# Feed-forward with both halves of the tokens as one 512-column operand, the sums added on DVE, SiLU on ACT

## Chip, cores and metric

The kernel runs on one core of one Trainium2 chip. The metric is the device time of one execution in microseconds, lower is better. An execution of the kernel before takes 2291.86 us in the median of three (2290.31 to 2293.44).

## The reference

A first block (attention, a recurrent branch, memory attention and a mixture of small experts, over 256 tokens of width 1024) is followed by two layers of a second kind. In each of these, four mixer branches are gated, summed and projected, and then comes the feed-forward part, the only one that the change touches:

```
h = rms_norm(x, norm2_g)
gt, up = jnp.split(h @ w_ffn_in, 2, axis=-1)          # 256 x 1024 times 1024 x 2*2816
return x + ((jax.nn.silu(gt) * up) @ w_ffn_out)       # 256 x 2816 times 2816 x 1024
```

All is in float32. The answer must keep more bits than one pass of TensorE in its fast float format (fp32r) gives, which is why the kernel splits operands, as told below.

## The kernel before

**Precision.** A value is held as a pair: `hi`, the value rounded to fp32r, and `lo`, the rest. A product is three matmuls into the same PSUM columns: hi by hi, hi by lo, lo by hi (`mm3`, L530 to L533, weights first). So each chunk of 128 x 128 weights and 256 tokens costs three matmuls of 256 columns, and a weight load before each.

**The stream of weights.** All weight matrices are cut into units of 128 x 1024 (512 KB) and stand in one list (`stream_plan`), and all engines walk through this list in the same order. For unit n:
- SyncE's queue fetches it into one of three `raw` buffers (L2397), once the low half of unit n - 3 is done.
- ACT rounds it into one of four `unit_hi` buffers (L1042) when it has landed and PE is through with unit n - 4.
- DVE or GpSimd subtracts and writes `unit_lo` (L1547 or L2256). In the feed-forward stages DVE does all of them; GpSimd does none (`lo_count`, L264).
- PE waits for `unit_lo` and multiplies (`fm_unit`, `tm_unit`).

ACT and DVE prepare units ahead of PE: when their own programs reach the work on unit n, they call `advance`, which first issues the high or the low half of unit n + 3 (`AHEAD`). An engine executes its instructions strictly in program order, so the order written in the loops below is the order of the work.

**The feed-forward stage.** Before it the normed tokens are turned and split into `hT2`, 8 chunks of 128 x 256 tokens, high and low halves in two tensors that lie one behind the other. There are `KF` = 22 pairs of units, gt i and up i, in turn on PE (L1014 to L1016), each of 8 chunks, so 24 matmuls, into one PSUM bank (256 of its 512 columns). Seven banks take turns: three stream banks and four side banks. Per pair:
- ACT (L1516 to L1525): high half of the unit three behind gt; wait for gt's matmuls; Tanh of half of gt from the bank into `t1`; high half of the unit three behind up; wait for DVE; copy of half the result, rounded, to `hidden_hi`.
- DVE (L2225 to L2235): low half of the unit three behind gt; wait for the Tanh; (tanh + 1) x gt into `t2`, which frees gt's bank; low half of the unit three behind up; wait for up's matmuls; product with up, which frees its bank; wait for `hidden_hi`; `hidden_lo`.

Then come 22 units of `ffn_out` on PE, each 12 matmuls of 512 columns, with the tokens as weights and the unit as moving operand. They sum up in the four side banks, which must therefore be free before the first of them (L1018). ACT and DVE have only conversions of weights meanwhile, and at the end DVE adds the banks to `X`. Layer 0's gt/up stage starts at 1571.48 us, layer 1's at 2101.97 us of the profiled span.

Of the kernel before, what the change touches and what calls it, by code (L numbers as in the profile page):

```python
# [14 lines left out]
P = 128  # L15
# [226 lines left out]
class Kernel:  # L242
# [164 lines left out]
    def layer_tiles(self, phase):  # L407
# [11 lines left out]
        self.hT2 = self.pair("hT2", [P, KD, TOKENS])  # L419
# [94 lines left out]
def pe_program(k):  # L514
# [25 lines left out]
    def fm_unit(key, i, rhs, chunks, outs=1, ready=None):  # L540
# [5 lines left out]
        for j in range(outs):  # L546
            for c in range(chunks):
                if ready is not None:
                    pe.wait_ge(*ready(c))
                a = (j * chunks + c) * P  # L550
                last = mm3(bank[:, j * TOKENS:(j + 1) * TOKENS], w.at(lambda t: t[:, a:a + P]),
                           rhs.at(lambda t: t[:, c, :]), c == 0, c == chunks - 1)
        last.then_inc(unit_mm, 1)
# [252 lines left out]
    def layer(l):  # L806
# [207 lines left out]
        for i in range(KF):  # L1014
            fm_unit(name("gt"), i, k.hT2, KD, ready=chunks_of(name("n2")) if i == 0 else None)
            fm_unit(name("up"), i, k.hT2, KD)  # L1016
# [12 lines left out]
def act_program(k):  # L1029
# [293 lines left out]
    def layer(l):  # L1323
# [192 lines left out]
        for i in range(KF):  # L1516
            n = advance(name("gt"), i)
            act.wait_ge(unit_mm, n + 1)
            if i >= 2:
                act.wait_ge(k.sem("hidden_lo"), KF * l + i - 1)  # L1520
            activation(k.t1[:, i % 2, :], k.bank[k.bank_of[name("gt"), i]][:, 0:TOKENS], ACT.Tanh, scale=0.5).then_inc(
                k.sem("ffn_tanh"), 1)
            advance(name("up"), i)
            act.wait_ge(*k.over[name("up"), i])
            split_hi(k.hidden.hi[:, i, :], k.t2[:, i % 2, :], "hidden_hi", 0.5)  # L1525
# [9 lines left out]
def dve_program(k):  # L1535
# [14 lines left out]
    def advance(key, i):  # L1550
        n = U[key, i]
        lo(n + AHEAD)
        at.unit = n + 1
        return n

# [404 lines left out]
    def layer(l):  # L1960
# [264 lines left out]
        for i in range(KF):  # L2225
            u, gt, up = k.t2[:, i % 2, :], (name("gt"), i), (name("up"), i)
            advance(*gt)
            dve.wait_ge(k.sem("ffn_tanh"), KF * l + i + 1)
            V.scalar_tensor_tensor(u, k.t1[:, i % 2, :], 1.0, k.bank[k.bank_of[gt]][:, 0:TOKENS], ALU.add,
                                   ALU.mult).then_inc(k.free[k.bank_of[gt]], 1)  # L2230
            dve.wait_ge(*k.over[gt])
            n = advance(*up)
            dve.wait_ge(unit_mm, n + 1)
            V.tensor_tensor(u, u, k.bank[k.bank_of[up]][:, 0:TOKENS], ALU.mult).then_inc(k.free[k.bank_of[up]], 1)
            half_lo(k.hidden.lo[:, i, :], u, k.hidden.hi[:, i, :], (k.sem("hidden_hi"), KF * l + i + 1), "hidden_lo")  # L2235
# [373 lines left out]
```

## Time and profile before

| | |
|---|---|
| median of three executions | 2291.86 us (2290.31 to 2293.44) |
| the profiled execution | 2293.15 us |
| its span, first to last instruction | 2291.7 us |
| granted TensorE clock, mean | 0.989 |
| PE busy | 2196.0 us, 96%, 15186 matmuls |
| weight loads (PEld) | 2043.6 us, 89% |
| DVE busy | 1342.7 us, 59% |
| ACT busy | 1206.8 us, 53% |
| GpSimd busy | 848.7 us, 37% |
| DMA | 369.57 MB, mean 161 GB/s |

PE is TensorE's matmuls and PEld its weight loads, which overlap them; DVE is VectorE, ACT is ScalarE. A matmul's busy time includes its way through the array, and the next one starts before it ends; what a matmul costs in a row of them is the distance between starts. L12 is line 12 of the kernel. Names of tiles are shortened: `hT` stands for `hT2` also, and buffers' numbers are left out. A granted clock of 1.00 is 2.4 GHz.

### The profile page before, as it was taken

The page shows a single profiled execution, that of the slowest core. Times are in us where ns is not written, and L with a number is a line of the kernel's source. Part 1 is how long each engine was busy: PE and PEld are TensorE (multiplying, and loading weights), DVE is VectorE, ACT ScalarE, POOL GpSimd, SP SyncE. Part 2 cuts the span into 40 slices and gives each one's busy share as a digit, 9 for nine tenths or more (in the row PEclk, how much of TensorE's full clock was granted, in tenths as well). Part 3 has the DMA queues.
Part 4 walks back from the last instruction along what each step waited for, and adds up shares of the span by engine and source line. Part 5 has one row for each costly group of instructions (what it writes and reads, how often), then busy time and mean ns, then how long its engine had stood idle before and what let it go on. Part 6 is the DMA issues. An engine that isn't in the chain of part 4 may idle for free.

```text
span 2291.7 us, 37987 instructions
## 1 busy us (share of the span) xinstructions
PE 2196.0 (96%) x15186; PEld 2043.6 (89%) x15186; DVE 1342.7 (59%) x2352; ACT 1206.8 (53%) x2068; POOL 848.7 (37%) x491
## 2 busy tenths in 40 slices
PE   8999899999999879999999999999999999899999
PEld 7988889999999867888888799899998899799997
DVE  3557652667644796666665764455654765546664
ACT  5657444444444795555555455645444355555443
POOL 4664436777400590000004675460001766461000
PEclk9999999999999999999999999999999999999999
DMA  5543455656565205666665544355665445355655
GB/s 207 158 128 113 158 168 173 186 155 184 170 183 182 90 2 172 194 193 193 193 193 167 184 150 145 113 165 165 184 185 177 153 149 160 111 157 165 184 182 160
DMA packets 102929, 369.57 MB, mean 161 GB/s; under 512 B 11362, under 2 KB 13794, under 8 KB 102116
## 3 DMA queue, kind: packets, MB, share of 16 engines
q1 hardware_dynamic: 102756, 367.15, 52.3%
q8 instruction: 122, 2.00, 0.4%
q14 instruction: 51, 0.42, 0.1%
HBM read 364.49 MB, written 2.62 MB: 160 GB/s over the span
## 4 chain that ended last, share of the span: by engine, by line
PE 78%; DVE 13%; ACT 5%; issue 1%; DMA 1%; POOL 1%; SPq 0%; DVEq 0%; ACTq 0%; POOLq 0%
PE stream_bank L531 14%; PE stream_bank L533 14%; PE stream_bank L532 14%; PE side_bank L531 10%; PE side_bank L533 10%; PE side_bank L532 10%; DVE first_hot L1933 2%; DVE experts L1923 2%; ACT unit_hi L1042 1%; PE side_bank L593 1%; DVE unit_lo L1547 1%; POOL unit_lo L2256 1%; ACT squares L1068 1%; PE side_bank L612 1%; PE side_bank L632 1%
## 5 line engine op out<-in xcount | busy, mean ns | idle before, releaser
L2256 POOL TENSOR_TENSOR unit_lo<-raw,unit_hi 128x1024 fp32r<-128x1024 f32 (+1 forms) x296 | 720.1, 2437 | 436.1 <-ACT unit_hi L1042 435.1
L1042 ACT ACTIVATE unit_hi<-raw 128x1024 fp32r<-128x1024 f32 (+1 forms) x678 | 708.5, 1045 | 199.9 <-PE side_bank L533 91.7
L1547 DVE TENSOR_TENSOR unit_lo<-raw,unit_hi 128x1024 fp32r<-128x1024 f32 (+1 forms) x382 | 470.1, 1231 | 407.3 <-ACT unit_hi L1042 406.6
L531 PE MATMUL stream_bank<-hT_hi,unit_hi 128*128 128x256 f32 x1672 | 493.1, 295 | 1.0 <-POOL unit_lo L2256 1.0
L532 PE MATMUL stream_bank<-hT_lo,unit_hi 128*128 128x256 f32 x1672 | 477.3, 285 | 0.0
L533 PE MATMUL stream_bank<-hT_hi,unit_lo 128*128 128x256 f32 x1672 | 477.1, 285 | 0.0
L531 PEld LDWEIGHTS stream_bank<-hT_hi,unit_hi 128*128 128x128 f32 x1672 | 325.0, 194 | 9.9 <-issue 6.3
L531 PE MATMUL stream_bank<-h2T_hi,unit_hi 128*128 128x256 f32 x1152 | 328.0, 285 | 2.6 <-DVE unit_lo L1547 2.6
L532 PE MATMUL stream_bank<-h2T_lo,unit_hi 128*128 128x256 f32 x1152 | 327.4, 284 | 0.0
L533 PE MATMUL stream_bank<-h2T_hi,unit_lo 128*128 128x256 f32 x1152 | 327.3, 284 | 0.0
L532 PEld LDWEIGHTS stream_bank<-hT_lo,unit_hi 128*128 128x128 f32 x1672 | 324.8, 194 | 1.6
L533 PEld LDWEIGHTS stream_bank<-hT_hi,unit_lo 128*128 128x128 f32 x1672 | 324.5, 194 | 0.0
L531 PEld LDWEIGHTS stream_bank<-h2T_hi,unit_hi 128*128 128x128 f32 x1152 | 222.5, 193 | 2.8 <-DVE unit_lo L1547 2.8
L532 PEld LDWEIGHTS stream_bank<-h2T_lo,unit_hi 128*128 128x128 f32 x1152 | 222.7, 193 | 0.0
L533 PEld LDWEIGHTS stream_bank<-h2T_hi,unit_lo 128*128 128x128 f32 x1152 | 222.6, 193 | 0.0
L2340 POOL TENSOR_TENSOR gmlp_ws<-gmlp_ws,layer_consts 128x128 f32<-128x128 f32 x8 | 3.4, 457 | 585.0 <-DMA gmlp_ws<-in_gmlp_ws_dram 585.0
L531 PE MATMUL side_bank<-unit_hi,expert_pair_hi 128*128 128x512 f32 x512 | 199.3, 389 | 1.9 <-DVE expert_pair_lo L1943 1.9
L533 PE MATMUL side_bank<-unit_hi,expert_pair_lo 128*128 128x512 f32 x512 | 199.2, 389 | 0.0
L532 PE MATMUL side_bank<-unit_lo,expert_pair_hi 128*128 128x512 f32 x512 | 199.2, 389 | 0.0
L1054 ACT ACTIVATE experts<-stream_bank 128x256 f32<-128x256 f32 x128 | 49.0, 383 | 180.4 <-PE stream_bank L533 180.3
L1084 ACT ACTIVATE expert_pair_hi<-experts 128x256 fp32r<-128x256 f32 x128 | 53.3, 418 | 171.8 <-PE side_bank L533 169.6
L1996 DVE SCALAR_TENSOR_TENSOR side_bank<-conv_in,cols,side_bank 128x256 f32<-128x256 f32 x232 | 113.3, 488 | 6.8
(336 smaller groups left out, 4036.9 us busy)
## 6 DMA issues: line engine op xcount, KB each, us to landing
raw<-in_peer_u_dram SPq DMA_DIRECT2D x128, 512.0 KB, 3.7
raw<-in_peer_v_dram SPq DMA_DIRECT2D x128, 512.0 KB, 3.6
raw<-in_gate_dram SPq DMA_DIRECT2D x64, 512.0 KB, 3.6
raw<-in_gt_dram SPq DMA_DIRECT2D x44, 512.0 KB, 3.6
raw<-in_up_dram SPq DMA_DIRECT2D x44, 512.0 KB, 3.7
raw<-in_ffn_out_dram SPq DMA_DIRECT2D x44, 512.0 KB, 3.6
raw<-in_branch_dram SPq DMA_DIRECT2D x32, 512.0 KB, 3.7
raw<-in_w_gate_dram SPq DMA_DIRECT2D x24, 512.0 KB, 3.6
```

The lines of the kernel that those rows point to most:

```text
L531: mm(out, l.hi, r.hi, start=start, stop=False)
L532: mm(out, l.hi, r.lo, start=False, stop=False)
L533: return mm(out, l.lo, r.hi, start=False, stop=stop)
L593: last = mm(bank[:, j * TOKENS + t * P:j * TOKENS + (t + 1) * P], x[:, t, c * P:(c + 1) * P], k.diag[:, t, :], start=True, stop=True)
L1042: activation(k.unit_hi[n % SPLIT_SLOTS][:, 0:w], k.raw[n % RAW_SLOTS][:, 0:w], ACT.Copy).then_inc(k.sem("unit_hi"), 1)
L1054: activation(dst, k.bank[b][:, 0:TOKENS], func, **kw).then_inc(k.free[b], 1)
L1084: activation(dst, src, ACT.Copy, scale=scale).then_inc(k.sem(sem), 1)
L1547: V.tensor_tensor(k.unit_lo[s][:, 0:w], k.raw[n % RAW_SLOTS][:, 0:w], k.unit_hi[s][:, 0:w], ALU.subtract).then_inc(unit_lo, 1)
L1923: V.tensor_tensor(view, view, k.bank[SIDE + n % 4][:, :].rearrange("p (t j) -> p j t", t=GROUP), ALU.mult).then_inc(k.free[SIDE + n % 4], 1)
L1933: last = V.tensor_scalar(fh[:, j, :], k.iota, k.slot_T[:, 0, t:t + 1], k.slot_T[:, 2, t:t + 1], ALU.is_equal, ALU.mult)
L1996: own.then(V.scalar_tensor_tensor(sums, k.cu[:, i, j:j + TOKENS], w(j), sums, ALU.mult, ALU.add))
L2256: G.tensor_tensor(k.unit_lo[s][:, 0:w], k.raw[n % RAW_SLOTS][:, 0:w], k.unit_hi[s][:, 0:w], ALU.subtract).then_inc(k.sem("unit_lo_pool"), 1)
```

## The change

- `hT2` becomes one tensor with the two halves side by side, `hT2_both`; `hT2` is a pair of views on it. Its place and size stay.
- PE: per chunk one matmul with the weights' high half on both halves of the tokens, 512 columns into the whole bank, and one with the weights' low half on the tokens' high half, 256 columns, added to the first 256. The bank then holds two sums, which are still to be added.
- DVE: a new `both_halves` adds the two halves of the bank with a `tensor_reduce` over pairs, into `t1` for gt and `t2` for up, and frees the bank. Then it multiplies the two and subtracts for `hidden_lo`.
- ACT: Silu on `t1`, in place, instead of Tanh out of the bank; it waits for DVE's sum where Tanh waited for PE. The copy to `hidden_hi` waits for the product.
- The factors of 0.5 of the tanh form are gone. The calls of `advance`, so the places where weights are converted, stay where they were.

```diff
--- before.py
+++ after.py
@@ -416,7 +416,8 @@
             c[n] for n in ("ret_cos", "ret_sin", "swap2", "tril", "half_ones"))
         self.decay = c["decay"].rearrange("p (h t) -> p h t", h=RET_HEADS)
         self.bias = self.place("bias", [P, SWA_HEADS, 2 * P])
-        self.hT2 = self.pair("hT2", [P, KD, TOKENS])
+        self.hT2_both = self.place("hT2", [P, 2, KD, TOKENS], F32R)
+        self.hT2 = Pair(self.hT2_both[:, 0, :, :], self.hT2_both[:, 1, :, :])
         self.t1, self.t2 = self.place("t1b", [P, 2, TOKENS]), self.place("t2b", [P, 2, TOKENS])
         overlay = self.top
         self.ys = self.pair("ys", [P, 16, TOKENS])
@@ -553,6 +554,22 @@
         last.then_inc(unit_mm, 1)
         at.unit = n + 1
 
+    def fm_both(key, i, rhs, both, chunks, ready=None):
+
+        n = U[key, i]
+        w = unit(n)
+        bank = take(rotation[turn[0] % len(rotation)], (key, i))
+        turn[0] += 1
+        for c in range(chunks):
+            if ready is not None:
+                pe.wait_ge(*ready(c))
+            a = c * P
+            mm(bank[:, :], w.hi[:, a:a + P], both[:, :, c, :], start=c == 0, stop=False, skip_group_check=True)
+            last = mm(bank[:, 0:TOKENS], w.lo[:, a:a + P], rhs.hi[:, c, :], start=False, stop=c == chunks - 1,
+                      skip_group_check=True)
+        last.then_inc(unit_mm, 1)
+        at.unit = n + 1
+
     def tm_unit(key, i, lhs, first, chunks, width, banks, start, stop, ready=None):
 
         n = U[key, i]
@@ -1012,8 +1029,8 @@
             pass
         rotation.extend(range(SIDE, SIDE + 4))
         for i in range(KF):
-            fm_unit(name("gt"), i, k.hT2, KD, ready=chunks_of(name("n2")) if i == 0 else None)
-            fm_unit(name("up"), i, k.hT2, KD)
+            fm_both(name("gt"), i, k.hT2, k.hT2_both, KD, ready=chunks_of(name("n2")) if i == 0 else None)
+            fm_both(name("up"), i, k.hT2, k.hT2_both, KD)
         del rotation[3:]
         banks = [[take(SIDE + 2 * t + h, (name("ffn_out"), t, h)) for h in range(2)] for t in range(TILES)]
         for i in range(KF):
@@ -1514,15 +1531,12 @@
         for _ in norm_hi(name("n2"), name("norm2"), k.hT2):
             pass
         for i in range(KF):
-            n = advance(name("gt"), i)
-            act.wait_ge(unit_mm, n + 1)
-            if i >= 2:
-                act.wait_ge(k.sem("hidden_lo"), KF * l + i - 1)
-            activation(k.t1[:, i % 2, :], k.bank[k.bank_of[name("gt"), i]][:, 0:TOKENS], ACT.Tanh, scale=0.5).then_inc(
-                k.sem("ffn_tanh"), 1)
+            advance(name("gt"), i)
+            act.wait_ge(*k.over[name("gt"), i])
+            activation(k.t1[:, i % 2, :], k.t1[:, i % 2, :], ACT.Silu).then_inc(k.sem("ffn_silu"), 1)
             advance(name("up"), i)
-            act.wait_ge(*k.over[name("up"), i])
-            split_hi(k.hidden.hi[:, i, :], k.t2[:, i % 2, :], "hidden_hi", 0.5)
+            act.wait_ge(k.sem("ffn_gated"), KF * l + i + 1)
+            split_hi(k.hidden.hi[:, i, :], k.t2[:, i % 2, :], "hidden_hi")
         for i in range(KF):
             advance(name("ffn_out"), i)
 
@@ -1552,6 +1566,11 @@
         lo(n + AHEAD)
         at.unit = n + 1
         return n
+
+    def both_halves(to, label):
+
+        b = k.bank_of[label]
+        V.tensor_reduce(to, k.bank[b][:, :].rearrange("p (a t) -> p t a", a=2), AXIS_X, ALU.add).then_inc(k.free[b], 1)
 
     def norm_sums(name):
         sq, r = k.small(name + "_sq", 2 * TILES), k.small(name + "_r", TILES)
@@ -2224,15 +2243,17 @@
             pass
         for i in range(KF):
             u, gt, up = k.t2[:, i % 2, :], (name("gt"), i), (name("up"), i)
-            advance(*gt)
-            dve.wait_ge(k.sem("ffn_tanh"), KF * l + i + 1)
-            V.scalar_tensor_tensor(u, k.t1[:, i % 2, :], 1.0, k.bank[k.bank_of[gt]][:, 0:TOKENS], ALU.add,
-                                   ALU.mult).then_inc(k.free[k.bank_of[gt]], 1)
-            dve.wait_ge(*k.over[gt])
+            n = advance(*gt)
+            dve.wait_ge(unit_mm, n + 1)
+            both_halves(k.t1[:, i % 2, :], gt)
             n = advance(*up)
             dve.wait_ge(unit_mm, n + 1)
-            V.tensor_tensor(u, u, k.bank[k.bank_of[up]][:, 0:TOKENS], ALU.mult).then_inc(k.free[k.bank_of[up]], 1)
-            half_lo(k.hidden.lo[:, i, :], u, k.hidden.hi[:, i, :], (k.sem("hidden_hi"), KF * l + i + 1), "hidden_lo")
+            both_halves(u, up)
+            dve.wait_ge(*k.over[up])
+            dve.wait_ge(k.sem("ffn_silu"), KF * l + i + 1)
+            V.tensor_tensor(u, u, k.t1[:, i % 2, :], ALU.mult).then_inc(k.sem("ffn_gated"), 1)
+            dve.wait_ge(k.sem("hidden_hi"), KF * l + i + 1)
+            V.tensor_tensor(k.hidden.lo[:, i, :], u, k.hidden.hi[:, i, :], ALU.subtract).then_inc(k.sem("hidden_lo"), 1)
         for i in range(KF):
             advance(name("ffn_out"), i)
         add_wide(name("ffn_out"), KF - 1)
```

## Rows read from the trace of the kernel before

**Rows 1.** The page's chain that ended last, share of the span by engine.
```profile
PE 78%; DVE 13%; ACT 5%; issue 1%; DMA 1%; POOL 1%; SPq 0%; DVEq 0%; ACTq 0%; POOLq 0%
```

**Rows 2.** Windows: length, busy us (instructions) per engine, granted clock, DMA share, GB/s.
```profile
775.00:860.00 85.00, 67.66 (x480) 58.10 (x480) 84.90 (x239) 83.10 (x238) 84.25 (x120) 1.00 0.00 1
1440.00:1450.00 10.00, 6.01 (x24) 4.59 (x24) 4.01 (x9) 6.42 (x18) 5.77 (x3) 0.72 0.25 75
1578.00:1690.00 112.00, 112.00 (x936) 112.00 (x935) 72.30 (x97) 52.76 (x79) 0.00 (x0) 1.00 0.61 184
```

**Rows 3.** PE's timeline: start us, us, engine line op, out<-in, tile shapes.
```profile
1571.48 0.36 PE L531 MATMUL side_bank<-hT_hi,unit_hi 128*128 128x256 f32 x1 [1.89 <-issue]
...
1698.25 0.40 PE L531 MATMUL side_bank<-unit_hi,hidden_hi 128*128 128x512 f32 x1
...
2101.97 0.36 PE L531 MATMUL stream_bank<-hT_hi,unit_hi 128*128 128x256 f32 x1
...
2228.65 0.28 PE L533 MATMUL stream_bank<-hT_hi,unit_lo 128*128 128x256 f32 x1
2228.77 0.40 PE L531 MATMUL side_bank<-unit_hi,hidden_hi 128*128 128x512 f32 x1
2229.00 0.40 PE L532 MATMUL side_bank<-unit_lo,hidden_hi 128*128 128x512 f32 x1
```

**Rows 4.** The instructions on hidden_hi: duration ns min/median/max, first and last start.
```profile
L532 PE MATMUL side_bank<-unit_lo,hidden_hi x176: 389/389/398, 1698.5 to 2288.2; 128*128 128x512 f32 x176
```

**Rows 5.** ACT's timeline, in brackets idle before and what ended it.
```profile
2104.06 1.28 ACT L1521 ACT_TABLE_LOAD   x1
...
2223.66 0.42 ACT L1084 ACTIVATE hidden_hi<-t2b 128x256 fp32r<-128x256 f32 x1 [2.01 <-DVE t2b L2234]
2223.99 1.04 ACT L1042 ACTIVATE unit_hi<-raw 128x1024 fp32r<-128x1024 f32 x1
2226.09 0.38 ACT L1521 ACTIVATE t1b<-stream_bank 128x256 f32<-128x256 f32 x1 [1.06 <-PE stream_bank L533]
2226.37 1.05 ACT L1042 ACTIVATE unit_hi<-raw 128x1024 fp32r<-128x1024 f32 x1
```

**Rows 6.** DVE's timeline over the last pair of layer 1's gt/up stage.
```profile
2224.11 0.42 DVE L1585 SCALAR_TENSOR_TENSOR hidden_lo<-t2b,hidden_hi 128x256 fp32r<-128x256 f32 x1 [0.48 <-ACT hidden_hi L1084]
2225.06 1.23 DVE L1547 TENSOR_TENSOR unit_lo<-raw,unit_hi 128x1024 fp32r<-128x1024 f32 x1 [0.52 <-ACT unit_hi L1042]
2227.52 1.23 DVE L1547 TENSOR_TENSOR unit_lo<-raw,unit_hi 128x1024 fp32r<-128x1024 f32 x1 [0.59 <-ACT unit_hi L1042]
2228.97 0.42 DVE L2234 TENSOR_TENSOR t2b<-t2b,stream_bank 128x256 f32<-128x256 f32 x1 [0.22 <-PE stream_bank L533]
```

**Rows 7.** Groups by line, shapes kept apart: busy us, mean ns, idle before.
```profile
L1601 DVE TENSOR_REDUCE smalls<-S 128x1 f32<-128x256 f32 x28 | 11.0, 411 | 0.2
L1601 DVE TENSOR_REDUCE smalls<-S 128x1 f32<-128x128 f32 x16 | 4.6, 286 | 0.5
L1923 DVE TENSOR_TENSOR experts<-experts,side_bank 128x512 f32<-128x512 f32 x64 | 43.2, 674 | 2.8 <-PE side_bank L795 2.7
L1054 ACT ACTIVATE ret_gate<-stream_bank 128x256 f32<-128x256 f32 x8 | 3.1, 383 | 7.9 <-PE stream_bank L533 7.9
L1362 ACT ACTIVATE conv_out<-conv_out,cols 128x256 f32<-128x256 f32 x8 | 4.8, 601 | 17.2 <-DVE conv_out L2023 17.1
L1102 ACT ACTIVATE S<-S,smalls 128x256 f32<-128x256 f32 x36 | 17.0, 497 | 12.7 <-DVE smalls L1615 12.7
L1084 ACT ACTIVATE hidden_hi<-t2b 128x256 fp32r<-128x256 f32 x44 | 18.4, 418 | 88.1 <-DVE t2b L2234 88.1
```

**Rows 8.** DVE's timeline, layer 1's stage start and layer 0's last gt.
```profile
2104.07 1.23 DVE L1547 TENSOR_TENSOR unit_lo<-raw,unit_hi 128x1024 fp32r<-128x1024 f32 x1
...
1695.99 0.42 DVE L2229 SCALAR_TENSOR_TENSOR t2b<-t1b,side_bank 128x256 f32<-128x256 f32 x1 [0.22 <-ACT t1b L1521]
```

**Rows 9.** The page's DMA issues: count, KB each, us to landing.
```profile
raw<-in_gt_dram SPq DMA_DIRECT2D x44, 512.0 KB, 3.6
```

## Prediction, made before the changed kernel was run

> **What bounds the kernel now.** I read four views, from the coarse to the fine. First the chain of waits: TensorE holds 78% of it and DVE 13% [rows 1], so the end is set by matmuls except in a few short stages. Then the two feed-forward stages, by windows: in 112 us of the first one PE is busy all 112, DVE 72.30 and ACT 52.76, GpSimd nothing, at a granted clock of 1.00 [rows 2]. By shares, PE is the only bound there, and DVE has room. Third, PE's timeline. The gt/up stage runs from 1571.48 to 1698.25 and from 2101.97 to 2228.77, about 126.8 us each [rows 3]; over 44 units of weights that is 2.88 us a unit, or 24 matmuls of 256 columns at 0.120 us. The matmuls of 512 columns in the ffn_out stage start 0.227 us apart: from 2229.00 to the last at 2288.2 [rows 3, 4], 261 steps, 59.2/261 = 0.2268.
>
> Last, the timelines of ACT and DVE over one pair of units, because shares don't show order. Both engines are in order, and in every pair they take turns: Tanh (2226.09), high half of a coming unit on ACT (2226.37 to 2227.42), its low half on DVE (2227.52 to 2228.75), the product with `up` (2228.97) [rows 5, 6]. The two hand work to each other four times in a pair of 5.76 us. Before the change this circle holds ACT 0.28 + 1.05, a step of 0.10, DVE 1.23 + 0.42, a step of 0.03, ACT 0.33 + 1.04, together 4.48 us, and then ACT needs nothing more from DVE: Tanh reads the bank itself. 4.48 is below 5.76, so ACT idles before Tanh until PE is done. That is the only reason why the stage is PE's.
>
> **PE's side of the change.** Per chunk three matmuls of 256 columns become one of 512 and one of 256. 24 x 0.120 = 2.88 us becomes 8 x (0.2268 + 0.120) = 2.774 us [rows 3, 4], a gain of 0.106 us a unit and of 88 x 0.106 = 9.3 us in both layers, if PE stays the bound. The moving operand is now two pieces of 256 far apart; no row has just that. Its price lies between nothing and, if it ran as two matmuls, 0.24 instead of 0.227, which gives 88 x 8 x 0.013 = 1.3 us back. What follows covers either.
>
> The Trainium skill ("TensorE: Matmul & The Clock Gate", Back-to-back issue gap) has the isolated gap at columns/2.4 plus 2.5 ns, 109 ns for 256 columns and 216 ns for 512. By it the unit goes only from 2.62 to 2.60 us and the gain is an estimated 2 us. The starts above are 120 and 227 ns apart, which disagrees with it.
>
> **What the evicting engines now do.** Durations first.
> - The sum of two halves, `tensor_reduce` of 128x512 out of PSUM into 128x256. There are reduces of 256 elements at 411 ns and of 128 at 286 [rows 7]: 0.977 ns an element, so 286 + 384 x 0.977 = 661 ns for 512. A two-input operation that reads a full bank through a strided view takes 674 ns [rows 7], and this view is strided in the same manner. I take 0.67. Low end: 0.42, an operation of 256 outputs [rows 6]; high end 0.84, twice that.
> - Silu in place, 256 columns: 383 ns out of PSUM, in the row of ret_gate [rows 7]. The one on SBUF takes 601 ns, but with two column operands, and one such operand makes a copy 497 rather than 418 ns; without both it is about 0.43. Only the step to ACT's next instruction counts below: 0.33, as from the copy of 418 ns at 2223.66 to 2223.99 [rows 5]; bounds 0.28 (Tanh) and 0.52.
> - The product is 0.42, hidden_hi 0.42 and hidden_lo 0.42 as now [rows 6, 7].
>
> By sums alone all is well: a pair costs DVE 2 x 1.23 + 2 x 0.67 + 0.42 + 0.42 = 4.64 us and ACT about 2.9, both below the 5.55 us that PE would need.
>
> But the order closes the circle. Silu now waits for DVE's reduce (`over[gt]`), where Tanh waited for PE. ACT's next weight conversion stands behind Silu; DVE's low half waits for that conversion; and the reduce of `up` stands behind the low half on DVE. The copy to hidden_hi waits for the product, the next conversion stands behind the copy, the next low half behind that, and the next gt reduce behind that low half. No step overlaps another:
> - first half: reduce 0.67, hand-over 0.03, Silu's step 0.33, conversion 1.05, hand-over 0.10, low half 1.23: 3.41 us
> - second half: reduce 0.67, its own wait 0.03, product 0.42, hand-over 0.03, copy's step 0.33, conversion 1.04, hand-over 0.03, low half 1.23: 3.78 us
>
> The hand-overs are read off [rows 5, 6]: 2227.42 to 2227.52, 2225.03 to 2225.06, 2224.08 to 2224.11. Sum: 7.19 us a pair against 5.55 on PE. Each turn of the circle yields the low halves of two units, and PE waits for each unit's low half. hidden_lo (0.42) lies beside a conversion and costs nothing. The transfers take 3.6 us to land [rows 9] and a raw buffer is asked for three units ahead, over 10 us at this pace, so DMA is covered.
>
> **The sum, layer 1.** The first reduce cannot begin before the low half that starts at 2104.07 ends, 2105.30 [rows 8]. Unit n of the stage (from 0) with n = 5 + 2j is ready (j + 1) x 7.19 us later. PE starts with a lead: unit 5 is ready at 2112.5 and wanted at 2101.97 + 5 x 2.774 = 2115.8. The lead of 3.3 us is used up at 7.19 - 5.55 = 1.64 a pair, so PE begins to wait in its fourth or fifth pair. The last unit, up 21, is ready at 2105.30 + 20 x 7.19 = 2249.1, where PE used to be through at 2228.77. The circle runs on for the last pair and holds the first ffn_out units too: number 47, the fourth of them, is ready at 2105.30 + 22 x 7.19 = 2263.5. From there ACT and DVE have only conversions, whose pace of 1.23 us beats PE's, and PE runs 19 units of 12 x 0.2268 = 2.72: to 2315.2. Now it ends at 2228.77 + 22 x 2.72 = 2288.6. Loss 26.6 us.
>
> **Layer 0.** The first reduce starts as gt 0 ends, at 1571.48 + 2.77 + 0.20 = 1574.45 (0.20 is what lies between 2228.77 and the product at 2228.97). Here gt 21 sits in a side bank, which the sum at 1695.99 reads [rows 8], which ffn_out must have free: its first unit starts after that reduce, 1574.45 + 21 x 7.19 + 0.67 = 1726.1. Three units later, 1734.3, number 47 has been ready since 1732.6. End 1734.3 + 51.7 = 1786.0 against 1698.25 + 59.8 = 1758.1: loss 27.9 us.
>
> Both layers: +54.5 us. The one table load stays (1.28 us each, from 2104.06) [rows 5] and is over before the first Silu. The profiled execution took 2293.15 us with a span of 2291.7, and is 1.3 us over the median of the three runs. 2293.15 + 54.5 = **2347.6 us**.
>
> The size hangs on the reduce, which stands in the circle twice. 0.01 us more in it is 43 x 0.01 = 0.43 us a layer, 0.86 in all: with 0.42 the time is 2326, with 0.84 it is 2362. Silu's step adds at most 43 x 0.19 = 8 us, and takes at most 2. PE's own pace hardly enters, as it waits in either case.
>
> **Rivals.**
> - **B, PE stays the bound (faster).** The mechanism: ACT and DVE run ahead by the three-unit lead and the sums of 4.64 and 2.9 us decide, not the order. Time 2293.15 - 9.3 = 2283.8. For it: the idle shares [rows 2]. Against it: the lead is used once, and each wait of the circle stands in the program. It decides if the circle is under 5.55 us, 1.6 less than the rows add up to. 7%.
> - **B2, the same with PE's gain gone**, by the columns alone: 88 x 0.02 = 2 us, 2291. 2%. Between, a circle near 5.8 us would give no change; nothing in the rows makes it so short. 1%.
> - **C, the reduce is far dearer** (over 0.84, say 1.34 as two reads of the bank): 86 x 0.67 = 58 us more, 2405. Against it: reduces here go by the element read. 6%.
> - **D, PE's clock falls.** PE would idle 1.64 of 7.19 us. In the stage from 775 to 860 us it was busy 67.66 of 85 in short pieces and the clock stayed at 1.00, the level of 2.4 GHz; over ten us with PE busy 6.01 it showed 0.72, partly at 1.2 [rows 2]. With units of twice 2.774 us a pair is 11.1 us: 2 x 22 x (11.1 - 5.76) = 235 us, 2528. 2%.
> - **A, the closed circle**: 82%, own range 2326 to 2370.
>
> **Numbers.** 2347.6 is A's. Range 2328 to 2368, the bounds of the reduce and of Silu's step trimmed to what is left of 8 in 10. The measurement of this kernel tells about 0.2% (4.6 us) from no change. Faster 0.07 (B), same 0.03 (B2 and the one between), slower 0.90 (A, C, D).
>
> **What would show it.** In the profile after: ACT idle before Silu released by DVE's reduce rather than by PE, and ACT's waits for PE gone; PE's waits before gt/up matmuls, some 1 to 2 us a pair, released by DVE's unit_lo; pairs 7.2 us apart from the fifth on, with the first four at PE's pace; the gt/up stages about 147 to 150 us instead of 126.8; DVE busy near 65% there, so no engine full. PE's starts after a 512-column matmul 0.227 us later, after a 256-column one 0.120. If the pairs come 5.55 us apart, B is right; if the reduce is not near 0.67, the size is off by 0.86 us for each 0.01.

## The result, and the profile after

The changed kernel takes 2339.36 us in the median of four executions (2336.71 to 2339.95) against 2291.09 us for the kernel before (2288.67 to 2293.44). The ratio is 1.0209, with a 95% interval of 1.0191 to 1.0226: 48 us slower. 2347.6 us was forecast, with a range of 2328 to 2368. The profiled execution took 2338.84 us, its span is 2337.5 us, 45.8 us over the span before.

The page of the changed kernel: busy time by engine, and the shares of the chain of waits.

```profile
PE 2210.6 (95%) x14482; PEld 2005.9 (86%) x14482; DVE 1375.5 (59%) x2396; ACT 1207.7 (52%) x2068; POOL 848.1 (36%) x491
...
PE 69%; DVE 18%; ACT 8%; issue 3%; POOL 1%; DMA 1%; SPq 0%; DVEq 0%; ACTq 0%; POOLq 0%
```

PE's share of the chain went from 78% [rows 1] to 69%, and DVE holds 18% of it and ACT 8%. The windows of the changed kernel, columns as in [rows 2], over a stretch of layer 0's gt/up stage and over 5 us just behind its end:

```profile
1580.00:1690.00 110.00, 99.56 (x529) 80.28 (x527) 71.08 (x95) 43.09 (x63) 0.00 (x0) 1.00 0.48 153
1720.00:1725.00 5.00, 5.00 (x14) 3.92 (x14) 3.69 (x5) 1.94 (x4) 0.00 (x0) 0.57 0.56 195
```

DVE is busy 71.08 of 110 us, 65%, and ACT 43.09, 39%. Neither is near full, and PE is no longer full either. The busy shares name no bound at all. Layer 0's weights were coming in at 184 GB/s [rows 2] and come at 153 now, so everything in the stage waits.

The order does name it. ACT's timeline over one pair (start, length, instruction, and in brackets the idle time before and what ended it):

```profile
1642.13 0.42 ACT L1536 ACTIVATE t1b<-t1b 128x256 f32<-128x256 f32 x1 [1.89 <-DVE t1b L1573]
1642.45 1.04 ACT L1059 ACTIVATE unit_hi<-raw 128x1024 fp32r<-128x1024 f32 x1
1645.85 0.42 ACT L1101 ACTIVATE hidden_hi<-t2b 128x256 fp32r<-128x256 f32 x1 [2.35 <-DVE t2b L2254]
1646.17 1.05 ACT L1059 ACTIVATE unit_hi<-raw 128x1024 fp32r<-128x1024 f32 x1
```

DVE's timeline over the same pair:

```profile
1641.41 0.68 DVE L1573 TENSOR_REDUCE t1b<-side_bank 128x256 f32<-128x512 f32 x1
1643.53 1.23 DVE L1561 TENSOR_TENSOR unit_lo<-raw,unit_hi 128x1024 fp32r<-128x1024 f32 x1 [1.43 <-ACT unit_hi L1059]
1644.67 0.68 DVE L1573 TENSOR_REDUCE t2b<-side_bank 128x256 f32<-128x512 f32 x1
1645.39 0.42 DVE L2254 TENSOR_TENSOR t2b<-t2b,t1b 128x256 f32<-128x256 f32 x1
1646.30 0.42 DVE L2256 TENSOR_TENSOR hidden_lo<-t2b,hidden_hi 128x256 fp32r<-128x256 f32 x1 [0.48 <-ACT hidden_hi L1101]
1647.25 1.23 DVE L1561 TENSOR_TENSOR unit_lo<-raw,unit_hi 128x1024 fp32r<-128x1024 f32 x1 [0.53 <-ACT unit_hi L1059]
1648.39 0.68 DVE L1573 TENSOR_REDUCE t1b<-stream_bank 128x256 f32<-128x512 f32 x1
```

Follow the arrows from hand to hand. The sum of gt starts at 1641.41 and Silu starts when it is done, 1642.13. The next conversion stands behind Silu (1642.45), the low half waits for it (1643.53), the sum of up stands behind the low half (1644.67), the product behind that (1645.39), the copy waits for the product (1645.85), a conversion stands behind the copy (1646.17), a low half waits for it (1647.25), and the next gt's sum comes at 1648.39. A turn takes 6.98 us, and in none of its steps do ACT and DVE work side by side on something that the circle needs. PE's timeline shows what is left for it, at the edges of two units:

```profile
1640.65 0.28 PE L568 MATMUL stream_bank<-hT,unit_lo 128*128 128x256 f32 x1
1641.55 0.50 PE L567 MATMUL stream_bank<-hT,unit_hi 128*128 128x512 f32 x1 [0.63 <-DVE unit_lo L1561]
...
1644.37 0.28 PE L568 MATMUL stream_bank<-hT,unit_lo 128*128 128x256 f32 x1
1644.81 0.50 PE L567 MATMUL stream_bank<-hT,unit_hi 128*128 128x512 f32 x1 [0.17 <-DVE unit_lo L1561]
```

After the last matmul of a unit (1640.65) the next one comes 0.90 us later instead of 0.12, and at the next edge 0.44 later, both released by the low half. The waits of all engines in the stretch from 1575 to 1722 us (total, times, longest):

```profile
ACT hidden_hi L1101 <- DVE t2b L2254: 49.4, 21, 2.4
DVE unit_lo L1561 <- ACT unit_hi L1059: 41.1, 42, 1.4
ACT t1b L1536 <- DVE t1b L1573: 39.7, 21, 1.9
PEld side_bank L567 <- DVE unit_lo L1561: 13.9, 20, 1.0
PEld stream_bank L567 <- DVE unit_lo L1561: 9.9, 13, 1.0
```

Before, ACT's Tanh waited for PE, 1.06 us in the pair of [rows 5], and so did DVE's product [rows 6]. Now ACT waits 39.7 us for DVE's sum of gt, DVE 41.1 us for ACT's conversions, ACT 49.4 us for DVE's product, and PE's weight loads 23.8 us for DVE's low halves.

**Where the time went.** The additions to `X` on DVE end the stage before each feed-forward part and the part itself, so their timeline gives the length of the part. A row with x2 or x4 is a group of additions, and its time is that of the first. Of the kernel before:

```profile
1561.69 1.28 DVE L1629 TENSOR_TENSOR X<-side_bank,X 128x512 f32<-128x512 f32 x2
...
1756.75 1.23 DVE L1547 TENSOR_TENSOR unit_lo<-raw,unit_hi 128x1024 fp32r<-128x1024 f32 x1 [1.50 <-ACT unit_hi L1042]
1757.90 2.48 DVE L1637 TENSOR_TENSOR X<-side_bank,X 128x512 f32<-128x512 f32 x4
...
2094.32 1.28 DVE L1629 TENSOR_TENSOR X<-side_bank,X 128x512 f32<-128x512 f32 x2
...
2286.79 2.73 DVE L1637 TENSOR_TENSOR X<-side_bank,X 128x512 f32<-128x512 f32 x4 [6.46 <-PE side_bank L533]
```

Of the changed kernel:

```profile
1558.72 1.28 DVE L1648 TENSOR_TENSOR X<-side_bank,X 128x512 f32<-128x512 f32 x2
...
1781.30 2.48 DVE L1656 TENSOR_TENSOR X<-side_bank,X 128x512 f32<-128x512 f32 x4
...
2117.97 1.28 DVE L1648 TENSOR_TENSOR X<-side_bank,X 128x512 f32<-128x512 f32 x2
...
2332.51 2.73 DVE L1656 TENSOR_TENSOR X<-side_bank,X 128x512 f32<-128x512 f32 x4 [6.46 <-PE side_bank L534]
```

From the group before a part to the group behind it, layer 0's part went from 1757.90 - 1561.69 = 196.21 us to 222.58, and layer 1's from 192.47 to 214.54. So layer 0 lost 26.4 us and layer 1 22.1. What lies between the two parts took 336.4 and 336.7 us. What lies ahead of layer 0, in which the change altered nothing but the tensor that `hT2` lies in, ended 3.0 us earlier in this execution. That is no more than the spread between executions: in a second profiled execution of the changed kernel the group at 1558.72 starts at 1557.17, and in those of the kernels below between 1555.81 and 1564.34. 26.4 + 22.1 + 0.2 - 3.0 = 45.7 us, all of the difference between the two profiled executions.

### The profile page after: what moved, and what is told of

Its sections match the earlier page's. It is cut to its first block, busy times and chain, and to the rows that moved or that the text cites. A ratio compares the mean times of both kernels' runs of the same rounds, so it can differ in the third digit from the quotient of the medians.

```text
span 2337.5 us, 36583 instructions
## 1 busy us (share of the span) xinstructions
PE 2210.6 (95%) x14482; PEld 2005.9 (86%) x14482; DVE 1375.5 (59%) x2396; ACT 1207.7 (52%) x2068; POOL 848.1 (36%) x491
## 4 chain that ended last, share of the span: by engine, by line
PE 69%; DVE 18%; ACT 8%; issue 3%; POOL 1%; DMA 1%; SPq 0%; DVEq 0%; ACTq 0%; POOLq 0%
PE stream_bank L532 12%; PE stream_bank L533 12%; PE stream_bank L534 12%; PE side_bank L532 8%; PE side_bank L533 7%; PE side_bank L534 7%; ACT unit_hi L1059 4%; DVE unit_lo L1561 3%; DVE first_hot L1952 2%; PE side_bank L567 2%; DVE experts L1942 2%; PE stream_bank L567 1%; DVE t2b L1573 1%; PE side_bank L610 1%; PE side_bank L568 1%
## 5 line engine op out<-in xcount | busy, mean ns | idle before, releaser
L532 PE MATMUL stream_bank<-hT,unit_hi 128*128 128x256 f32 x976 | 287.6, 295 | 0.0
L533 PE MATMUL stream_bank<-hT,unit_hi 128*128 128x256 f32 x976 | 278.6, 285 | 0.0
L534 PE MATMUL stream_bank<-hT,unit_lo 128*128 128x256 f32 x976 | 278.4, 285 | 0.0
L532 PEld LDWEIGHTS stream_bank<-hT,unit_hi 128*128 128x128 f32 x976 | 189.5, 194 | 7.6 <-issue 6.3
L533 PEld LDWEIGHTS stream_bank<-hT,unit_hi 128*128 128x128 f32 x976 | 189.6, 194 | 0.7
L534 PEld LDWEIGHTS stream_bank<-hT,unit_lo 128*128 128x128 f32 x976 | 189.3, 194 | 0.0
L567 PE MATMUL side_bank<-hT,unit_hi 128*128 128x512 f32 x392 | 143.6, 407 | 16.5 <-DVE unit_lo L1561 14.6
```

Of the source, the lines that this page charges most:

```text
L532: mm(out, l.hi, r.hi, start=start, stop=False)
L533: mm(out, l.hi, r.lo, start=False, stop=False)
L534: return mm(out, l.lo, r.hi, start=False, stop=stop)
L567: mm(bank[:, :], w.hi[:, a:a + P], both[:, :, c, :], start=c == 0, stop=False, skip_group_check=True)
```

## The experiments

"Layer 0" and "layer 1" below are these lengths, from the profiled execution of each kernel. The median of the kernel before on the same chip was 2291 to 2293.5 us throughout.

| kernel | median us | ratio to before, 95% | layer 0 | layer 1 |
|---|---|---|---|---|
| before | 2291.09 | | 196.2 | 192.5 |
| changed | 2339.36 | 1.0191 to 1.0226 | 222.6 | 214.5 |
| PE's part alone | 2284.61 | 0.9945 to 0.9972 | 191.5 | 190.1 |
| evicting part alone | 2342.41 | 1.0195 to 1.0226 | 222.9 | 214.5 |
| conversion ahead of Silu | 2283.89 | 0.9946 to 0.9974 | 191.6 | 187.8 |
| copy deferred | 2288.15 | 0.9967 to 0.9990 | 195.3 | 189.6 |
| both deferred | 2283.80 | 0.9948 to 0.9975 | 193.9 | 187.8 |
| changed, again | 2341.18 | 1.0191 to 1.0219 | 222.9 | 214.6 |
| half of the sum | 2316.19 | 1.0079 to 1.0110 | 211.6 | 202.9 |
| banks turned in layer 0 | 2338.95 | 1.0188 to 1.0216 | 216.2 | 221.7 |
| banks turned in both | 2333.34 | 1.0160 to 1.0188 | 216.2 | 214.7 |
| PE kept warm in the wait | 2336.93 | 1.0174 to 1.0202 | 220.2 | 214.6 |
| conversion ahead, banks turned | 2282.39 | 0.9942 to 0.9968 | 191.8 | 187.8 |
| conversion ahead, again | 2279.41 | 0.9930 to 0.9962 | 191.6 | 187.8 |

### PE's part alone

The matmuls of the changed kernel with the eviction of the kernel before. The bank's upper half is never read, so this kernel leaves out the product of the weights' high half with the tokens' low half:

```diff
+ fm_both(name("gt"), ...), fm_both(name("up"), ...)      # as in the changed kernel
  activation(k.t1[:, i % 2, :], k.bank[...][:, 0:TOKENS], ACT.Tanh, scale=0.5)   # as before
  V.scalar_tensor_tensor(u, k.t1[...], 1.0, k.bank[...][:, 0:TOKENS], ...)       # as before
```

> PE's part of the change alone: matmuls of 512 and 256 columns as in the changed kernel, but ACT and DVE evict as before (Tanh out of the bank's first 256 columns). The second sum, weights' high half by tokens' low half, is left out of the result. Theory (the closed circle of ACT and DVE costs the time, PE's part gains 0.106 us a unit): units 2.774 us apart, PE busy throughout both gt/up stages, 88 x 0.106 = 9.3 us faster than before, about 2282. Rival (the moving operand of two far pieces, or the wait for weights, makes PE slower): over 2291, and the 512-column matmuls start more than 0.24 us apart from the next. By the columns alone (the Trainium skill, TensorE page, Back-to-back issue gap): 2289 and not 2282.

Measured: 2284.61 us against 2292.87, a ratio of 0.9959 (0.9945 to 0.9972), so 8.3 us faster where 9.3 was expected. PE has no wait in either gt/up stage; the window of layer 0's:

```profile
1580.00:1690.00 110.00, 110.00 (x636) 96.23 (x636) 73.82 (x100) 53.80 (x80) 0.00 (x0) 1.00 0.63 190
```

PE's part is a gain by itself, and the loss is in the eviction. The interval of the ratio is a gain of 6 to 13 us. The 2 us that the prediction estimated from the Trainium skill ("TensorE: Matmul & The Clock Gate", Back-to-back issue gap) lie outside it.

### The evicting part alone

Three matmuls of 256 columns again, the middle one into the upper half of the bank; DVE and ACT as in the changed kernel. This kernel leaves out a product of each unit's first chunk: by the Trainium skill ("PSUM — Partial Sum Buffer", The four PSUM rules) a start flag clears the marks of the whole bank, so that the third matmul overwrites what the first one wrote. No run here looked into that. The instructions, their sizes and their waits are those of the full product.

```diff
-            mm(bank[:, :], w.hi[...], both[:, :, c, :], start=c == 0, stop=False, ...)
+            mm(bank[:, 0:TOKENS], w.hi[...], rhs.hi[:, c, :], start=c == 0, stop=False, ...)
+            mm(bank[:, TOKENS:], w.hi[...], rhs.lo[:, c, :], start=c == 0, stop=c == chunks - 1, ...)
```

> The evicting part of the change alone: PE runs three matmuls of 256 columns per chunk as before (2.88 us a unit, pair 5.76), the middle one into the bank's upper half, so that DVE's sum, Silu on ACT and all waits are those of the changed kernel. Theory: the circle of 6.98 us a pair sets the pace, PE's own pace doesn't enter: 2339 to 2342. Rival (part of the loss comes from the 512-column matmuls): clearly less than 2339, nearer 2291.

Measured: 2342.41 us, and both layers as long as in the changed kernel within 0.3 us (222.9 and 214.5), although PE's units are 0.1 us longer. As long as PE's pair (5.76 us here) is shorter than the circle, the time doesn't depend on how PE multiplies.

### Each half of the circle opened

The first moves one line on ACT:

```diff
             advance(name("gt"), i)
+            advance(name("up"), i)
             act.wait_ge(*k.over[name("gt"), i])
             activation(k.t1[...], k.t1[...], ACT.Silu).then_inc(k.sem("ffn_silu"), 1)
-            advance(name("up"), i)
```

> The changed kernel with one line moved: ACT converts the unit three behind up before it waits for DVE's sum of gt and does Silu, not after. Same instructions, same sizes. Theory (closed circle): the step over Silu and the conversion behind it leaves the circle; what is left, from the rows of the changed kernel, is 0.68 + 1.14 + 0.72 + 0.46 + 0.32 + 1.08 + 1.14 = 5.54 us a pair, just PE's own 5.55, so nearly all of the 48 us comes back: 2282 to 2289. Rival (the cost is in the sum of DVE's work, or in PE's new shapes): no change from 2339, since neither is touched.

Measured: 2283.89 us, 0.9960 of before (0.9946 to 0.9974). All of the loss is gone, with the same instructions, sizes and engines. DVE's timeline of this kernel shows that the step over Silu is cut out:

```profile
1642.48 1.23 DVE L1561 TENSOR_TENSOR unit_lo<-raw,unit_hi 128x1024 fp32r<-128x1024 f32 x1 [0.52 <-ACT unit_hi L1059]
1643.63 0.69 DVE L1573 TENSOR_REDUCE t1b<-side_bank 128x256 f32<-128x512 f32 x1
1644.23 1.22 DVE L1561 TENSOR_TENSOR unit_lo<-raw,unit_hi 128x1024 fp32r<-128x1024 f32 x1
1645.44 0.69 DVE L1573 TENSOR_REDUCE t2b<-side_bank 128x256 f32<-128x512 f32 x1
...
1648.03 1.23 DVE L1561 TENSOR_TENSOR unit_lo<-raw,unit_hi 128x1024 fp32r<-128x1024 f32 x1 [0.53 <-ACT unit_hi L1059]
```

The low half now starts at 1644.23, 0.60 behind the sum's start, where it took 2.12 in the changed kernel; it has nothing to wait for. The pairs are 5.55 us apart (1642.48, 1648.03), which is PE's pace, and the window of the same stretch has PE busy throughout:

```profile
1580.00:1690.00 110.00, 110.00 (x636) 97.00 (x635) 89.16 (x120) 56.97 (x80) 0.00 (x0) 1.00 0.63 188
```

DVE is busy 81% here, more than in the slow kernel, and PE doesn't wait for it once.

The second defers only the copy to `hidden_hi` and the subtraction, behind the next pair's first conversion, and leaves Silu and the conversion behind it in the changed order:

```diff
             advance(name("gt"), i)
+            if i:
+                act.wait_ge(k.sem("ffn_gated"), KF * l + i)
+                split_hi(k.hidden.hi[:, i - 1, :], k.t2[:, (i - 1) % 2, :], "hidden_hi")
...
-            act.wait_ge(k.sem("ffn_gated"), KF * l + i + 1)
-            split_hi(k.hidden.hi[:, i, :], k.t2[:, i % 2, :], "hidden_hi")
```

> The changed kernel with the other half of the circle opened: Silu and the conversion behind it stay in the changed order, only the copy to hidden_hi and the subtraction for hidden_lo go behind the next pair's first conversion. Theory: the circle is 0.72 + 0.32 + 1.08 + 1.14 + 0.72 + 0.46 + 1.14 = 5.58 us a pair, just above PE's 5.55: 2283 to 2288. Rival (only Silu's wait for DVE matters): near 2339, as that wait is untouched.

Measured: 2288.15 us, just above the 2283 to 2288 expected. DVE's timeline, and the next Silu on ACT:

```profile
1641.56 0.68 DVE L1576 TENSOR_REDUCE t1b<-stream_bank 128x256 f32<-128x512 f32 x1
...
1645.53 0.42 DVE L2264 TENSOR_TENSOR t2b<-t2b,t1b 128x256 f32<-128x256 f32 x1
1645.88 1.22 DVE L1564 TENSOR_TENSOR unit_lo<-raw,unit_hi 128x1024 fp32r<-128x1024 f32 x1
1647.01 0.41 DVE L2249 TENSOR_TENSOR hidden_lo<-t2b,hidden_hi 128x256 fp32r<-128x256 f32 x1
1647.35 0.68 DVE L1576 TENSOR_REDUCE t1b<-side_bank 128x256 f32<-128x512 f32 x1
1648.07 0.42 ACT L1539 ACTIVATE t1b<-t1b 128x256 f32<-128x256 f32 x1 [1.65 <-DVE t1b L1576]
```

The pairs' sums of gt start 5.79 us apart, not 5.58: `hidden_lo` now stands on DVE between the low half and the sum, 0.34 us to a turn (1647.01 to 1647.35), which I had left out, and the low half behind the product waits for nothing and starts after 0.35 us instead of 0.46. The lead covers what 5.79 lies above PE's pair, so PE hardly waits in the stage. Silu waits for DVE here as in the changed kernel (1.65 us), and the loss is gone all the same. So it isn't that wait that costs, but that it closes a circle with the other one.

With both of them:

> As the one before, and the copy to hidden_hi and the subtraction for hidden_lo of pair i move into pair i + 1, behind the next conversion. Theory: no circle is left; DVE needs about 4.5 us a pair and ACT 2.9, PE 5.55. PE bound, 2291 - 9.3 = 2282, the fastest of all. Rival (DVE's sums with PSUM operands disturb, or PE's shapes cost): 2291 or more.

Measured: 2283.80 us, where 2282 and the fastest of all were expected. It is not faster than the single line: once PE is the bound, more freedom for the others is worth nothing.

### How much of the sum stands in the circle

DVE copies the bank's lower half instead of adding the halves, so one product is left out:

```diff
-        V.tensor_reduce(to, k.bank[b][:, :].rearrange("p (a t) -> p t a", a=2), AXIS_X, ALU.add)...
+        V.tensor_copy(to, k.bank[b][:, 0:TOKENS])...
```

> The changed kernel with DVE's reduce of 512 columns replaced by a copy of the bank's first 256, some 0.40 to 0.42 us instead of 0.68; the second sum is left out of the result. Waits and order as in the changed kernel. Theory (each reduce stands in the circle, 43 times a layer): 0.26 x 86 = 22 us less, about 2317, and pairs 6.46 us apart instead of 6.98. Rival (DVE has room, 65% busy, so a shorter operation on it changes nothing): 2339.

> The changed kernel unaltered, on the chip of the next three, so that small differences can be read. Both theories: 2339.

Measured: 2316.19 us beside 2341.18 for the changed kernel on the same chip, 25 us less where 22 were worked out; in the profiled executions the two layers are 11.2 and 11.8 us shorter, 23 together. DVE's timeline:

```profile
1641.33 0.42 DVE L1573 COPY t2b<-side_bank 128x256 f32<-128x256 f32 x1
...
1647.79 0.42 DVE L1573 COPY t2b<-stream_bank 128x256 f32<-128x256 f32 x1
```

The pairs are 6.46 us apart (1641.33, 1647.79), as worked out. On an engine that is busy two thirds of the time, 0.26 us less in one instruction came back in full, twice a turn.

### The bank of layer 0's last gt, and the clock

In the changed kernel PE waits 4.84 us ahead of layer 0's first ffn_out unit, for the bank in which gt 21 lies. PE's timeline around it:

```profile
1714.10 0.28 PE L568 MATMUL stream_bank<-hT,unit_lo 128*128 128x256 f32 x1
1719.21 0.76 PE L532 MATMUL side_bank<-unit_hi,hidden_hi 128*128 128x512 f32 x1 [4.84 <-DVE t1b L1573]
1719.78 0.63 PE L533 MATMUL side_bank<-unit_lo,hidden_hi 128*128 128x512 f32 x1
...
1724.41 0.39 PE L532 MATMUL side_bank<-unit_hi,hidden_hi 128*128 128x512 f32 x1
1724.63 0.39 PE L533 MATMUL side_bank<-unit_lo,hidden_hi 128*128 128x512 f32 x1
```

The matmuls of 512 columns before the wait start 0.23 us apart from what follows them; the first behind it runs 0.76 us and the next ones start 0.43 us apart, until 1724.41, when 0.22 returns. In the window of [1720, 1725] above, the granted clock is 0.57: mostly the lower of its two levels, 1.2 GHz.

Twelve steps take 5.20 us (1719.21 to 1724.41) instead of 12 x 0.227 = 2.72, so the low clock cost 2.5 us there.

Turning the order of banks by one in layer 0:

```diff
         rotation.extend(range(SIDE, SIDE + 4))
+        turn[0] += l == 0
```

> The changed kernel with the order of banks turned by one in layer 0, so that gt 21 sits in a stream bank there too and the first ffn_out unit need not wait for its sum. In the changed kernel PE waits 4.8 us at that place and the granted clock shows 0.57 in the 5 us behind it. Theory 1 (only the wait): layer 0 loses what layer 1 does; the first three units come earlier but the fourth is ready as before, 1.8 us less. Theory 2 (the wait, and a fallen clock behind it, in which a 512-column matmul takes 628 ns and not 389): 4 to 5 us less, granted clock 1.00 throughout that stretch. Rival: nothing, 2339.

Measured: 2338.95 us, no change that can be told from 2341.18, where 4 to 5 us less (or 1.8 for the wait alone) were expected. But the parts tell more: layer 0 took 6.6 us less and layer 1 7.0 more. I had not seen that the turn stays for layer 1. Two windows of this kernel, behind the end of layer 0's stage and of layer 1's:

```profile
1720.00:1725.00 5.00, 4.30 (x19) 3.27 (x18) 3.90 (x4) 2.91 (x3) 0.00 (x0) 1.00 0.56 194
2270.00:2275.00 5.00, 3.22 (x8) 2.55 (x9) 3.80 (x5) 1.36 (x2) 0.00 (x0) 0.50 0.54 170
```

The low clock is in layer 1 now: behind a wait of 8.0 us there (2263.76 to 2271.78) the granted clock is 0.50. The stall moved with the bank. With the turn taken back before layer 1 (`turn[0] += (1, 6)[l]`):

> The run with the banks turned by one in layer 0 carried the turn into layer 1: from the last sums before a stage to the sums after it, layer 0 took 216.2 us instead of 222.9 and layer 1 221.7 instead of 214.6, with the granted clock at 0.50 in layer 1. So the stall moved and was not gone. Here the turn is taken back before layer 1, so that both layers' gt 21 sits in a stream bank. Theory: the bank wait costs 6.7 us where it occurs, of which the order of work explains 1.8; 6 to 7 us less than the changed kernel's 2341 on this chip, 2334 to 2335, both layers 20 to 22 us over before. Rival (the 6.7 us are something else of layer 0 or 1): 2339 to 2341.

Measured: 2333.34 us, 1.0174 (1.0160 to 1.0188), with 216.2 and 214.7 us: 7.8 us less than the changed kernel again, though on another chip; by the layers' lengths it is 6.6, as expected. To part the wait from the clock, the next one leaves the wait and gives PE work in it:

```diff
         del rotation[3:]
+        if l == 0:
+            keep_warm(name("ffn_out"))
         banks = [[take(SIDE + 2 * t + h, ...
```

> The changed kernel with eight matmuls on constants (256 columns of full float32 each, as the kernel runs them elsewhere ahead of a norm, some 3.4 us) put on PE into an unused bank just before it waits for layer 0's ffn_out banks. The wait stays. Theory (behind the wait the clock is low, and that costs more than the wait itself): granted clock 1.00 behind it, matmuls of 389 ns, layer 0 some 3 to 5 us shorter than 222.9, the whole 2336 to 2338. Rival (the wait is the cost): layer 0 unchanged at 222.9.

Measured: 2336.93 us; layer 0 took 220.2 us. PE's timeline:

```profile
1715.23 3.62 PE L599 MATMUL side_bank<-base_consts 128*128 128x256 f32 x16
1720.23 0.47 PE L532 MATMUL side_bank<-unit_hi,hidden_hi 128*128 128x512 f32 x1 [1.39 <-DVE t1b L1575]
1720.54 0.39 PE L533 MATMUL side_bank<-unit_lo,hidden_hi 128*128 128x512 f32 x1
```

The first ffn_out matmul starts as late as before, 160.5 us into the part, behind the sum of gt 21, but runs 0.47 us; the second starts 0.31 behind it, and those after it 0.23 apart. That is worth 2.3 to 2.6 us of layer 0: the clock's part, below the 3 us that I had expected as a minimum. It agrees with the 2.5 us read off the rows above. The length of the layer tells this, not the whole time, whose interval (1.0174 to 1.0202) overlaps that of the changed kernel. By the Trainium skill ("TensorE: Matmul & The Clock Gate", Why this matters for your kernels) gaps of PE ahead of a burst of matmuls put it back to the half clock; the trace agrees at this wait of 4.84 us, while the waits of up to 0.7 us within the stage left the clock at 1.00.

The other 4.0 us between 220.2 and 216.2 are two waits. At the stage's start gt 0 sits in a side bank, too, which the norm has to free: PE's first matmul comes 9.79 us behind the last addition to `X` in layer 0 (1558.72 to 1568.51), and 7.65 in layer 1 (2117.97 to 2125.62). With the banks turned it is 7.66 in layer 0 (1559.65 to 1567.31). The rest, about 2 us, is near the 1.8 that the wait at the end had been put at; no run has that wait alone.

### The fastest

The conversion moved ahead of Silu, alone and with the banks turned in both layers:

> The kernel that converts before it waits for Silu's operand, unaltered, on the chip of the one beside it: 2283.9 by both theories.

> The kernel that converts before it waits for Silu's operand (2283.9 us), and in layer 0 the banks turned by one, turned back before layer 1. In every kernel so far whose gt 0 of layer 0 sits in a side bank, PE's first matmul of that stage comes 9.79 us after the last sums of the stage before it, and 7.65 us where it sits in a stream bank, since a side bank has first to be freed by the norm. Theory: 2.1 us less in layer 0, 2281.8, the fastest of all. Rival (the norm's DVE work is late anyway, and PE would wait at the next chunk instead): no change, 2283.9.

Measured: 2279.41 us (0.9946, 0.9930 to 0.9962) alone and 2282.39 us (0.9955, 0.9942 to 0.9968) with the turned banks, which had been expected 2.1 us ahead of the other. The turn brought its 2.1 us at the start of layer 0 (1559.77 to 1567.42, 7.65) and lost them again in the stage, where PE's pace was slower, as told next. The version with one moved line has the lowest median, though its interval overlaps those of the other kernels at 2282 to 2285 us: 9.0 us and 13.7 us below the kernel before in its two tests, about 0.5%.

**What stayed open.** One chunk (two matmuls) starts 0.3467 us behind the one before it in some stages and 0.3533 in others, the same throughout a stage. In layer 0 the kernel with one moved line has the shorter pace and the one with turned banks the longer. In layer 1 both kernels have 0.3467. With PE's part alone it is the shorter in layer 0 and the longer in layer 1; with both deferred the other way round. 352 chunks times 0.0066 is 2.3 us a layer, which is just what these layers differ by in the table (191.6 against 193.9, 187.8 against 190.1). The pace isn't tied to the kernel: in layer 0 the changed kernel's units start 2.827 us apart before PE begins to wait in one profiled execution (8 x 0.3533) and 2.773 in the other (8 x 0.3467). So the order of banks need not be what lost the 2.1 us, and a difference of 2.3 us a layer between two profiled executions, or of as much between two kernels bound by PE, shows nothing about the kernels by itself. No experiment was made on the cause. The kernel before has 0.120 a matmul, 0.360 a chunk, in both layers.

## Why the prediction held, point by point

The mechanism held: the order of waits closes a circle that is longer than PE's pair. Two terms of the sum did not. The low half was put into the circle at its recorded length instead of the distance to the next start, and the clock behind the wait for gt 21's bank was put at nothing. The first made the forecast too high, the second too low, and that they partly cancel is luck.

- **The bound before, and why.** Right. The circle of 4.48 us was below PE's 5.76, and ACT waited for PE.
- **PE's gain of 9.3 us if it stays the bound.** Right: 8.3, 9.0 and 9.1 us in three kernels that are bound by PE, in the first test of each. The unit was put at 2.774 us; 8 x 0.3467 = 2.774 and 8 x 0.3533 = 2.826 are what came. The bound of 1.3 us for two far pieces was too narrow for the second value, 2.3 us a layer, if the two pieces are its cause, which isn't shown.
- **The reduce, 0.67 us.** Right: 0.683 in the groups of the changed kernel over 1575 to 1722 us, and Silu 0.417 with a step of 0.32 (0.33 forecast):

```profile
L1573 DVE TENSOR_REDUCE t1b<-side_bank 128x256 f32<-128x512 f32 x12 | 8.2, 683 | 0.0
L1536 ACT ACTIVATE t1b<-t1b 128x256 f32<-128x256 f32 x21 | 8.8, 417 | 39.7 <-DVE t1b L1573 39.7
```

- **The closed circle.** Right, and shown: opening either of its halves takes the loss away, doing PE's part alone has none of it, doing the evicting part alone has all of it.
- **The length of a turn, 7.19 us.** Too long: 6.98. The first half took 1644.67 - 1641.41 = 3.26 instead of 3.41, the second 3.72 instead of 3.78. I had counted the low half at its length, 1.23. The next instruction on DVE starts 1.14 us after it (1643.53 to 1644.67), before its recorded end, as instructions on ACT do, for which I had read the step and not the length. That is 0.18 of the 0.21 us. The step of 0.10 from conversion to low half behind Tanh was 0.04 behind Silu; the slightly dearer sums and hand-overs took some of it back. Before, DVE always waited for something behind a low half in this stage [rows 6], so no row of the stage showed its step. The end of the ffn_out stage did: in the timeline of the kernel before under "Where the time went", the addition to `X` starts 1.15 us behind the low half ahead of it (1756.75 to 1757.90), which runs 1.23.
- **Layer 1, +26.6 us.** 22.1. With 22 turns of 6.98 instead of 7.19 the same sum gives 26.6 - 4.6 = 22.0.
- **Layer 0, +27.9 us.** 26.4. With the right turn the sum gives 27.9 - 4.4 = 23.5, and 2.5 us came from what the sum lacked: the clock behind the wait for gt 21's bank. That makes 26.0; the last 0.4 is open. I had found that wait, which is 1.7 us in the prediction's sum and 1.8 with the measured turn, and I had weighed the clock only as a rival for the whole stage (D). Within the two parts it fell once, at the one place where PE idled for long.
- **How long the lead lasts.** Nearly: PE begins to wait in the sixth pair of both layers (in layer 0 a step of 0.45 instead of 0.35 at 1600.12 and 0.73 at the next edge), not in the fourth or fifth. The turn is shorter and PE's own pair was 5.65 us in this execution instead of 5.55, so the lead is eaten more slowly, 1.33 us a pair instead of 1.64.
- **DVE near 65% busy, stages of 147 to 150 us.** 65%, and 145.8 us for layer 1's (2125.62 to 2271.4), a little under the stated 147, again by the turn.
- **The rivals.** B (the sums of busy time decide) is what the kernels with an opened circle do, not the changed one. C fell with the reduce at 0.683. D did not happen in the stage, where the clock stayed at 1.00.

The forecast of +54.5 us was 9 us too high by the turn and 2.5 too low by the clock, which leaves 48.0. The two layers lost 26.4 + 22.1 = 48.5 us. The executions of the two kernels differ by 48.3 in the median, and by 45.7 in the profiled ones, where the part ahead of layer 0 was 3.0 us shorter.

## What to carry to other kernels

When work moves between two in-order engines, add up the circle of waits between them, not their busy times: an engine at 65% can be the bound, and 0.26 us less in each of two instructions of its circle was worth 0.52 us a turn. A wait is cheap as long as one direction of the hand-over has slack; look for the second wait that closes the ring, and put work that depends on neither side (here the next conversion) ahead of one of them. To size a circle take the distance between starts, not the length of an instruction, and look for the one long wait at a stage's border, behind which TensorE's clock was low here (2.5 us).

## What the runs showed of the hardware that I had not expected

- On DVE an independent instruction starts before the recorded end of the one ahead: 1.14 us after the start of a low half of 1.23, and 0.60 after the start of a sum of 0.69 (1643.63 to 1644.23 above). One that waits for a semaphore of the one before starts 0.72 after a sum of 0.68.
- A wait of 4.84 us on PE cost 2.5 us more behind it, in some twelve matmuls of 512 columns, most of them 0.43 us apart instead of 0.23; waits of 0.6 and 0.2 us in turn, every 3.5 us, left the clock at 1.00.
- The pair of a 512- and a 256-column matmul has two paces, 0.3467 and 0.3533 us, each constant through a stage, and the same kernel showed either in the same layer.
